# Where the weights of the first two tiles go, and who scales, copies and waits for them

**Trace summary.** One profiled execution on the slowest core, in us unless ns is written; L12 is line 12 of the kernel. 1 busy time (PEld: TensorE's weight loads), 2 busy tenths in 40 slices (PEclk: granted clock), 3 DMA queues, 4 the chain that ended last, 5 costly groups with the idle time before them and its releaser, 6 DMA issues.

```text
span 1422.8 us, 19543 instructions; the slowest of 8 cores (1388.0 to 1422.8 us)
## 1 busy us (share of the span) xinstructions
PE 1282.3 (90%) x6690; PEld 616.4 (43%) x6690; DVE 669.3 (47%) x882; ACT 536.3 (38%) x1017; POOL 192.0 (13%) x300
## 2 busy tenths in 40 slices
PE   2478958999978999989998999999999999999996
PEld 1234423455433445434553445544454445444542
DVE  1226631344395734437345553447345644456335
ACT  1352204453414435242643435342643435242531
POOL 2301100111141301002110111001110201001101
PEclk9977768999989999999999999999999999999999
DMA  9996283896753746335552546444452656434531
GB/s 171 211 129 142 60 89 44 209 211 108 155 179 139 243 181 222 134 134 189 179 208 89 205 152 222 161 154 172 178 208 89 212 177 233 141 126 160 196 118 60
DMA packets 64717, 227.32 MB, mean 160 GB/s; under 512 B 6438, under 2 KB 34156, under 8 KB 46700
## 3 DMA queue, kind: packets, MB, share of 16 engines
q1 hardware_dynamic: 35420, 198.23, 40.7%
q0 software_dynamic: 29200, 27.84, 14.3%
HBM read 216.13 MB, written 37.75 MB: 178 GB/s over the span
## 4 chain that ended last, share of the span: by engine, by line
PE 73%; DVE 13%; DMA 6%; issue 4%; ACT 3%; POOL 0%; DVEq 0%; POOLq 0%; ACTq 0%; SPq 0%
PE ps L513 50%; PE ps L523 15%; DVE arena L882 4%; DMA arena<-w_ada 3%; DMA arena<-w_in 2%; DVE arena L819 1%; DVE arena L887 1%; PE ps L566 1%; PE ps L648 1%; PE ps L634 1%; PE ps L558 1%; PE ps L635 1%; PE ps L641 1%; DVE arena L839 1%; DVE arena L924 1%
## 5 line engine op out<-in xcount | busy, mean ns | idle before, releaser
L513 PE MATMUL ps<-arena 128*128 128x512 bf16 x4096 | 919.7, 386 | 47.1 <-DMA arena<-w_in 19.9
L513 PEld LDWEIGHTS ps<-arena 128*128 128x128 bf16 x4096 | 402.3, 99 | 534.0 <-issue 101.2
L523 PE MATMUL ps<-arena 128*128 128x512 bf16 x1024 | 243.3, 398 | 22.4 <-DVE arena L931 13.8
L523 PEld LDWEIGHTS ps<-arena 128*128 128x128 bf16 x1024 | 102.4, 102 | 157.0 <-issue 62.8
L882 DVE TENSOR_TENSOR arena<-arena 128x1024 f32<-128x1024 f32 (+3 forms) x80 | 99.1, 1239 | 80.4 <-ACT arena L754 74.6
L795 DVE TENSOR_SCALAR arena<-arena 128x1024 bf16<-128x1024 f32 x32 | 31.8, 994 | 115.5 <-POOL arena L983 115.5
L854 DVE SCALAR_TENSOR_TENSOR arena<-arena,ps 128x256 f32<-128x256 f32 x128 | 53.0, 477 | 61.5 <-PE ps L641 61.5
L909 DVE TENSOR_TENSOR arena<-ps,arena 128x512 bf16<-128x512 f32 x64 | 44.1, 689 | 66.2 <-PE ps L513 66.2
L743 ACT ACTIVATE arena<-ps 128x256 bf16<-128x256 f32 x128 | 47.2, 383 | 64.4 <-PE ps L635 64.4
L1007 POOL COPY arena<-arena 128x32 f32<-128x32 f32 x32 | 9.8, 305 | 448.1 <-ACT arena L754 448.1
L819 DVE TENSOR_TENSOR_SCAN arena<-arena 128x512 f32<-128x512 bf16 x32 | 36.6, 1206 | 64.7 <-ACT arena L697 64.7
(11 more groups left out here) (98 smaller groups left out, 1030.5 us busy)
## 6 DMA issues: line engine op xcount, KB each, us to landing
arena<-wscr SPq DMA_DIRECT2D x120, 1024.0 KB, 5.2
arena<-x SPq DMA_DIRECT2D x64, 512.0 KB, 7.2
wscr<-arena SPq DMA_DIRECT2D x20, 1024.0 KB, 9.7
y<-arena SPq DMA_DIRECT2D x32, 512.0 KB, 6.0
arena<-w_in POOLq DMA_DIRECT2D x14, 1024.0 KB, 15.1
arena<-w_ada POOLq DMA_DIRECT2D x6, 1024.0 KB, 34.2
arena<-w_pool_out POOLq DMA_DIRECT2D x2, 1024.0 KB, 15.7
arena<-w_gla_out POOLq DMA_DIRECT2D x2, 1024.0 KB, 12.0
```

The costliest lines, as they stand in the source:

```text
L513: r = eng.matmul(pb, lhsT=sl[:, k, c0:c0 + 128], rhs=rhs[:, k, :], start=(k == 0), stop=(k == 7))
L523: r = eng.matmul(pp[:, cb * 512:(cb + 1) * 512], lhsT=lhs[:, k, s * 128:(s + 1) * 128], rhs=sl[cb][:, k, :], start=(k == 0), stop=(k == 7))
```

**Timings so far.**

- three runs: 1410.98, 1413.98, 1581.06 us; median 1413.98 us
- the profiled execution: 1424.35 us
- its spans: 1388.0 (core 1) to 1422.8 us (core 6)
- core 6: PE, DVE, ACT, POOL busy: 1282.3, 669.3, 536.3, 192.0 us
- core 6: mean granted TensorE clock: 0.955
- HBM read, written by a core: 216.13 MB, 37.75 MB

**Task.**

```python
mod = silu(c) @ w_ada + b_ada                     # w_ada: 1024 x 3072
shift, scale, gate = split(mod, 3)
h = rmsnorm(x, g_norm) * (1 + scale) + shift
pv, pg, q, k, v, gg, a_low, mg_pool, mg_gla = split(h @ w_in)   # w_in: 1024 x 7184
pooled = mean of the last 2, 4, 8 or 16 tokens of pv, by group of 256 channels, minus pv
y_pool = (pooled @ w_pool_group by group) * pool_scale * silu(pg)
log_a = log_sigmoid(a_low @ w_alpha_up + b_alpha) / 16
o = gated linear attention of (q, k, v, log_a), 4 heads, in chunks
y_gla = rmsnorm(o, g_gla_head) * silu(gg)
merged = sigmoid(mg_pool) * (y_pool @ w_pool_out) + sigmoid(mg_gla) * (y_gla @ w_gla_out)
y = rmsnorm(x + gate * (merged @ w_out), g_final)
```

**Modification.** Seven things change.

1. The host lays the weights out in whole blocks: `w_blk[name]` is [128, 4096] f32, one row of 16 KB a partition, where a partition's part of a block was eight rows of 2 KB. The small vectors come as one tensor `cols` of columns, so the eight loads and their transpose go. The two pv blocks come transposed (pvT), so FT and ScalarE's copies of it go. w_pool_group and the al columns come in one piece each.
2. `PAIR` gives every block of the first two tiles a home of its own choice: v0, v1, gat0, gat1, pvT0, pvT1, wo0 and wo1 go into buffers that are not yet or no longer in use (the y tiles, the attention's y, merged, q, v), and their loads are issued as early as those are free; the others stay in the four slots.
3. A block's copy to `wscr` is written at the step where the second tile begins to use it (`FIRST`), not the first tile.
4. The x rows of tile 1 wait for pg1 to have landed.
5. The pool groups go from window 16 down to 2 (`POOL`), in every tile; pg1 and pv1 come ahead of pg0 and pv0.
6. ScalarE's part of up is split: the exponentials behind the scan are a step ux. It stands some steps later in the first two tiles, and right behind up elsewhere.
7. The gate is spread over the partitions by TensorE: VectorE makes eight diagonal matrices (gdg), two f32 matmuls with a matrix of ones (gb) add them up, VectorE copies. wso moves from GpSimd to VectorE and stands earlier, among the last mgg steps.

The core of the diff:

```diff
+PAIR = [("scl0", "s0", ("setup", 0, 0), None, None), ("scl1", "s1", ("setup", 0, 0), None, None),
+        ("shf0", "s2", ("setup", 0, 0), None, None), ("shf1", "s3", ("setup", 0, 0), None, None),
+        ("pg1", "s0", ("ada", 0, 0), ("ada", 0, 0), None), ("pg0", "s1", ("ada", 0, 1), ("ada", 0, 1), None),
+        ("pvT1", "vt0", ("ada", 0, 1), None, None), ("pvT0", "q0", ("ada", 0, 1), None, None),
+        ("v0", "yoA", ("ada", 0, 1), None, None), ("v1", "yoB", ("ada", 0, 1), None, None),
+        ("gat0", "y0", ("ada", 0, 1), None, None), ("gat1", "m0", ("ada", 0, 1), None, None),
+        ("q", "s0", ("pg", 1, 5), ("pg", 1, 5), "pg1"), ("k", "s1", ("pg", 1, 1), ("pg", 1, 1), "pg0"),
+        ("gg0", "s2", ("pv", 1, 5), ("pv", 1, 5), "pv1"), ("gg1", "s3", ("pv", 1, 1), ("pv", 1, 1), "pv0"),
...
+        ("wo0", "vt0", ("S2", 0, 3), ("dS", 0, 3), None),
...
+        ("wgo0", "s2", ("mgp", 1, 7), ("mgp", 1, 7), "mgp1"), ("wo1", "vt1", ("S2", 1, 3), ("dS", 1, 3), None),
...
+FIRST = {"pv1": ("pv", 1, 6), "pv0": ("pv", 1, 2), "pg1": ("pg", 1, 6), "pg0": ("pg", 1, 2), "v0": ("v", 1, 0), "v1": ("v", 1, 0),
+         "q": ("q", 1, 0), "k": ("k", 1, 0), "wo0": ("wo", 1, 0), "wo1": ("wo", 1, 0)}
...
+POOL = [6, 7, 4, 5, 2, 3, 0, 1]
...
-    out = [("pg", 0, j) for j in range(4)]
-    out += [("XP", 1, s) for s in range(NSUB)] + [("XF", 1, 0)]
-    out += [("pg", 0, j) for j in range(4, 8)] + [("al", 0, 0), ("pg", 1, 0), ("up", 0, 0), ("pg", 1, 1)]
-    out += [("FT", 0, 0), ("pg", 1, 2), ("pg", 1, 3), ("FM", 0, 0), ("FT", 0, 1), ("pg", 1, 4), ("pg", 1, 5), ("FM", 0, 1)]
-    out += [("pv", 0, 0), ("pv", 0, 1), ("pg", 1, 6), ("pv", 0, 2), ("pv", 0, 3), ("pg", 1, 7)] + [("pv", 0, j) for j in range(4, 8)]
+    out = [("pg", 0, j) for j in POOL]
+    out += [("al", 0, 0)] + [("XP", 1, s) for s in range(NSUB)] + [("XF", 1, 0), ("FM", 0, 0), ("FM", 0, 1), ("up", 0, 0)]
+    out += [("pg", 1, 6), ("pg", 1, 7), ("FM", 0, 2), ("pg", 1, 4), ("FM", 0, 3), ("pg", 1, 5), ("ux", 0, 0)]
+    out += [("pv", 0, 6), ("pv", 0, 7), ("pg", 1, 2), ("pg", 1, 3), ("pv", 0, 4), ("pv", 0, 5), ("pg", 1, 0), ("pg", 1, 1)]
+    out += [("pv", 0, j) for j in POOL[4:]]
...
-    out += [("v", 1, 0), ("al", 1, 0), ("v", 1, 1), ("up", 1, 0), ("v", 1, 2), ("v", 1, 3)]
+    out += [("v", 1, 0), ("al", 1, 0), ("v", 1, 1), ("up", 1, 0), ("v", 1, 2), ("v", 1, 3), ("ux", 1, 0)]
...
-        if f == 32:
-            out.append(("gbc", 0, 0))
+        if f == 24:
+            out.append(("gdg", 0, 0))
+        if f == 27:
+            out.append(("gb", 0, 0))
+        if f == 53:
+            out.append(("wso", 0, 0))
...
+        if f == 60:
+            out.append(("wsg", 0, 0))
+        if f == 62:
+            out += [("wso", 0, 1), ("wsg", 0, 1)]
...
-        if j in (2, 6):
-            out.append(("wso", 0, j // 4))
...
+                elif step == "ux":
                     w.wait_ge(S["g_scan"], 4 * (ti + 1))
...
+                elif step == "wso":
+
+                    sl, there = place_of("wo%d" % i, 0)
+                    w.wait_ge(S[there[0]], there[1])
+                    w.wait_ge(S["e_gb"], 1)
+                    g5 = gate_bc[:, i * 512:(i + 1) * 512]
+                    eng.tensor_tensor(out=sl, in0=sl, in1=g5.unsqueeze(1).to_broadcast([128, 8, 512]), op=ALU.mult).then_inc(S["w_so"], 1)
...
+                elif step == "load" and ti == 0:
+                    name, key, _, used, kept = PAIR[i]
+                    if used:
+                        w.wait_ge(S["m_" + used[0]], done(*used))
+                    if kept:
+                        w.wait_ge(S[copied[kept][0]], copied[kept][1])
+                    eng.dma_start(out=home[key].rearrange("p k n -> p (k n)"), in_=dr["w_blk"][NAMES.index(name)]).then_inc(S[landed[name][0]], 16)
...
+                    if ti == 1:
+
+                        w.wait_ge(S[landed["pg1"][0]], landed["pg1"][1])
                     eng.dma_start(out=xt[n % 2], in_=dr["x"][r0:r0 + 128, :]).then_inc(S["d_x%d" % (n % 2)], 16)
```

More of the change, by code:

```diff
@@ L214, in tile_steps @@
     if nxt:
[L215 removed]
+        out += [("up", ti + 1, 0), ("ux", ti + 1, 0)]
     out += [("wo", ti, s) for s in range(1, NSUB)]
@@ L235, in steps @@
         out += [("fin", NT - 1, s), ("ys", NT - 1, s)]
-    users = {}
+    behind = {}
+    for n, (_, _, step, _, _) in enumerate(PAIR):
+        behind.setdefault(step, []).append(("load", 0, n))
     blocks = stream(NT)
[L239 to L245, removed]
-        else:
-            key = {5: ("S2", 1, 3), 4: ("wgo", 1, 7)}[slot_of(n)]
-        users.setdefault(key, []).append(n)
+    for m, (name, ti) in enumerate(blocks):
+        if m < 6:
+            step = ENTER[TURN[m]][0]
+        else:
+            kind, i = BLAST[blocks[m - 6][0]]
+            step = (kind, blocks[m - 6][1], i)
+        behind.setdefault(step, []).append(("load", 1, m))
     full = []
@@ L251, in steps @@
         full.append(st)
[L252 to L255, removed]
+        full += behind.get(st, [])
     return full
 def stream(NT):
[L261 to L276, removed]
+    return [(b, ti) for ti in range(2, NT) for b in USE]
 def psum_turns(order):
@@ L340, in build_nc @@
     din("x", [NTOK, D])
[L341 to L347, removed]
-    din("w_alpha_up", [16, 512])
[L349 to L353, removed]
+    din("cols", [128, 54])
+    din("w_blk", [len(NAMES), 128, 4096])
+    din("w_al", [128, 128])
+    din("w_pool_group", [128, 2048])
+    din("w_alpha_up", [16, 512])
     din("g_final", [D])
@@ L356, in build_nc @@
     scr = nc.dram_tensor("wscr", [len(USE), 128, 8 * 512], BF16, kind="Internal").ap()
-    src_view = {nm: dr[nm].rearrange("(k p) n -> p k n", p=128) for nm in ("w_in", "w_pool_out", "w_gla_out", "w_out", "w_ada")}
-    gscr = nc.dram_tensor("gscr", [D], F32, kind="Internal").ap()
     order = steps(NT)
@@ L362, in build_nc @@
     blocks = stream(NT)
[L363 to L364 removed]
+    place = {b: m for m, b in enumerate(blocks)}
     landed, copied = {}, {}
     count = {}
[L368 to L376 removed]
+    for name, home, _, _, _ in PAIR:
+        count["d_in_" + home] = count.get("d_in_" + home, 0) + 16
+        landed[name] = ("d_in_" + home, count["d_in_" + home])
+    for st in order:
+        for name in USE:
+            if FIRST[name] == st:
+                key = "d_keep_" + HOME[name]
+                count[key] = count.get(key, 0) + 16
+                copied[name] = (key, count[key])
     with ExitStack() as es:
@@ L471, in done, with place_of @@
             return number[(kind, ti, i)]
+        def place_of(name, ti):
+            if ti < 2:
+                return home[HOME[name]], landed.get(name)
+            m = place[(name, ti)]
+            return slots[TURN[m % 6]], ("d_w%d" % TURN[m % 6], 16 * (m // 6 + 1))
         def own(ti):
@@ L503, in block_in @@
                     w.wait_ge(S["w_so"], int(name[2]) + 1)
-                return slots[slot_of(n)]
+                return sl
             def columns(kind, ti, j, blk, rhs):
@@ L649, in tensor @@
                     r.then_inc(S["m_oTp"], 1)
+                elif step == "gb":
+                    w.wait_ge(S["k_diag"], 1)
+                    bank_free("gb", 0, 0)
+                    pb = ps1("gb", 0, 0, 2)
+                    for h in range(2):
+                        r = eng.matmul(pb[:, h * 512:(h + 1) * 512], lhsT=onesf, rhs=diag[:, 4 * h:4 * h + 4, :].rearrange("p c n -> p (c n)"),
+                                       start=True, stop=True)
+                    r.then_inc(S["m_gb"], 1)
                 elif step == "wpo":
@@ L910, in vector @@
                 elif step == "wsg":
-                    nb = place[("wgo%d" % i, 0)]
-                    w.wait_ge(S[landed[nb][0]], landed[nb][1])
-                    sl = slots[slot_of(nb)].rearrange("p (k two) n -> p k two n", two=2)
+                    sl, there = place_of("wgo%d" % i, 0)
+                    w.wait_ge(S[there[0]], there[1])
+                    sl = sl.rearrange("p (k two) n -> p k two n", two=2)
                     for par in range(2):
```

307 lines of the change are left out of this document (136 added, 171 removed), and 7 rows, old and new, of tables (BLAST, PAIR).

**After the run.** New time over old: 0.9629, so faster.

The changed kernel takes 1359.45 us (median of four runs, 1358.33 to 1359.96), the kernel before 1410.98 us in the same comparison (three runs, 1410.09 to 1413.98). The ratio is **0.9629 [0.961, 0.9648]**: 3.7% faster, some 52 us. The forecast was 1352 us. Runs in a second, slower state, as that of 1581.06 us, are left out of every ratio and median from here on.

The account below looks back on a forecast made before the run. Matmuls bound the kernel where TensorE is busy; the loss was idle in the first two tiles and the clock. +1 - 34 - 5 - 11 + 2 - 15 = -62 us off the 1413.98 median gives 1352 us, range 1320 to 1394.

Parts of the forecast that it names:

- The start: Up to the end of tile 0's pg, first al and tile 1's XP (78 us): +1 us; -5 with faster blocks.
- Rival A: Start: x gets next to nothing until q0 drains, x(1,3) at 110 us, +43, 1394 us; chance 0.08.
- the rule of the Trainium skill on packets: DMA engines alternate between queues packet by packet, so longer q0 packets leave x less: +1 becomes anything up to +43.
- 78 to 213 us: Up to kTp of tile 0: waits on weights and exp chain, FT transposes and cold restart go: -34 us.
- 15 us more: 78 to 213 us: other end of that step, with 2.4 GHz all along, 320 matmuls 46 ns shorter each.
- The cores that set the median lose to the same waits: Whole kernel: reason to take the -62 us, reckoned on the profiled execution's core 6, off the median, giving 1352 us.
- 213 to 258 us: ScalarE evicts v(1,2) and v(1,3) while VectorE scans, no longer behind its exponentials: -5 us.
- 258 to 464 us: Scaling of w_out leaves GpSimd, which held VectorE: -11 us; TensorE spreads the gate by two f32 matmuls: +2.
- The steady tiles: Reversed pool groups shorten five waits before kTp, 9 us, and slow matmuls behind, 6 more: -15 us, near end -9.
- B: Clock rival: 262 ns a matmul goes on to the end of the pair on the slowest core, +41, 1393 us; chance 0.12.
- C: The wait comes back: queued blocks take 15.1 us each, q and k land 23 us too late, 1375 us; chance 0.10.
- D: Slower: whole rows cast at a fraction of the rate; 1532 us at 20 us a block; chance 0.05.

Follow-up runs that it names:

- run 2: Changed kernel with weight blocks stored in short rows again (2 KB read, 1 KB written), the wait on pg1 kept: ratio 0.9562 to the kernel before.
- run 1: Changed kernel without the wait of tile 1's x rows on pg1: ratio 0.9485 to the kernel before, 1335.7 us.
- run 4: Changed kernel with both no wait of tile 1's x on pg1 and short block rows: ratio 0.953 to the kernel before.
- run 7: Changed kernel with v0, v1, q and k loaded later, homes unchanged: ratio 0.9731 to the kernel before.
- run 8: Changed kernel with ux directly behind up again in the first two tiles: ratio 0.9715 to the kernel before.
- run 9: Changed kernel with w_out scaled on GpSimd again at its old, late steps, the gate still by TensorE: ratio 0.9709 to the kernel before.
- run 10: Changed kernel with w_out scaled on GpSimd, but at the new, earlier steps: ratio 0.965 to the kernel before.
- run 6: Changed kernel with all block copies written at the first tile's use again: ratio 0.9629 to the kernel before.

**Why the prediction was right or wrong, step by step.**

The direction and about the size of the whole came as forecast: some 52 us by the ratio (54.5 off the 1413.98 that the sum started from), where 62 were reckoned. The parts did not all come so, and errors hid each other.

**The start was mis-sized: +17 instead of +1.** Pg came at 49.8 us, near the 48 forecast, and stood from 62 until 85.5 instead of until 69. The step that failed is "an x tile lands 8.5 us after its issue beside other traffic". That row is a median over transfers beside short packets; here the second x tile of a pair was awaited for 18.1 us, and tile 1's last was squared at 83.7 us, not 68. Rival A had the mechanism, but put it at +43: x was squeezed, not starved. Its sign, tile 1's XP after 85 us, is what the trace shows (93.4). The prediction weighed the rule of the Trainium skill on packets and gave A a chance of 0.08; run 2 agrees with the rule, worth 9 us here, and run 1 shows that the added wait, which the sum had costed by its landing time alone, is worth 20. They overlap, as run 4 shows.

**78 to 213 us: on core 6 -50 instead of -34, on core 5 -37.** After the start's end at 95.4 us kTp follows 85.6 us later, where the forecast had 100. On core 6 the difference is the clock: 262 ns a matmul was carried over, and 217 came; that end stood in the text as "15 us more". On core 5, which ran at 217 ns already, kTp stood 122 us behind the start's end, and the -34 is about right. Of its terms, run 7 brings back 14 us (12.9 in waits, where core 6 before had 14.2 for q and 4.7 for v1), run 8 7.0 up to kTp (of 9.4); FT was not undone by itself. VectorE's pooling, taken as 0 of 0 to 5, held TensorE up 0.4 us. That kTp came at 181 us, next to the forecast 179, is luck: the start is 16 us later than reckoned and the stretch behind it 14 us shorter, and nothing about either step is proved by that landmark.

**"The cores that set the median lose to the same waits"** holds for the waits, but not for the sum. It was made on core 6 and came within 3 us of it (-65 against -62). But core 6 reached kTp 13.4 us after core 5, by its slower matmuls, and the runs that set the median end where core 5 does. There the change is worth 52 us, much as on the medians: against the sum 16 less at the start, 3 more up to kTp, 8.5 more in the two stages behind it, 5 less in the steady tiles.

**213 to 258 us: -10 instead of -5.** The step that was named, ux, is right, and its price too low: the sum took the wait of the earlier trace rows alone, and not the matmuls behind it. Core 5 before, and core 4 after, where the wait is gone:

```profile
226.55 14.93 PE L513 MATMUL ps<-arena 128*128 128x512 bf16 x56 [6.65 <-ACT arena L714]
```

```profile
198.99 13.98 PE L524 MATMUL ps<-arena 128*128 128x512 bf16 x64
```

The wait is 6.65 us, and the 56 matmuls behind it take 2.7 us more than at the pace of the other row: 9.3 of the 9.5 us. On core 6 it is 5.3 us of wait and the slow pace, which reaches to 235 us there.

**258 to 464 us: -12 to -13 for -9.** The size is near, and run 9 gives 11 of it back; no VectorE instruction of 8 us stands near wgo. But the sum put the 11 us down to the engine, with the place as its cover, and by run 10 the engine is 3.6 of it and the place 7. The gate's f32 matmuls took 1.72 us for the 2 taken. The copies cost nothing that shows, as run 6 says.

**The steady tiles: -10 instead of -15.** Both terms of the sum came. The wait at kTp fell by 8.7 us for the 9 reckoned (1.1 us each, as in tile 2), and the slow matmuls behind it, "6 more", are gone, 6.5 us by the timelines: core 6 before, and core 4 after, in a tile each.

```profile
988.58 1.40 PE L613 MATMUL ps<-arena 128*128 128x128 bf16 x16 [2.93 <-DVE arena L839]
989.77 4.99 PE L523 MATMUL ps<-arena 128*128 128x512 bf16 x16
```

```profile
776.39 3.62 PE L534 MATMUL ps<-arena 128*128 128x512 bf16 x16
```

What the sum left at nothing is "Tile 2 to 7's waits at wo stay". The waits do stay, but the matmuls behind some of them became slower. Core 6 before in tile 3, and core 4 after in tile 3 and at the last wo:

```profile
781.69 4.90 PE L523 MATMUL ps<-arena 128*128 128x512 bf16 x16 [3.43 <-DVE arena L931]
```

```profile
726.52 6.49 PE L534 MATMUL ps<-arena 128*128 128x512 bf16 x16 [3.43 <-DVE arena L953]
...
1332.09 15.66 PE L534 MATMUL ps<-arena 128*128 128x512 bf16 x64 [2.16 <-DVE arena L948]
```

In tile 2 the same 16 went from 5.06 to 6.50 us, and the last 64 took 13.97 us before: 4.7 us are lost there together. Over the eight cores the stage from O2 to the end fell by 13.0 us in the median (899.2 to 886.2); core 4's 888.9 is the longest. Why these matmuls became slower was not tried.

B, C and D did not come: beyond 260 us only matmuls behind a wait are slow on core 4, no wait on w_blk stands past 100 us, and a block took 6.6 us of q0's engines (2824 us by 16 by 26.6).

**What to carry to other kernels.**

A wait that holds one queue's transfers back to give another's way has a price that its landing time doesn't show: find what the held data release, and whether the shielded transfer gets any faster (here it did not, for 20 us). Where a load waits in an in-order queue, read what stands behind it before moving what it waits for. Price a wait of TensorE with the matmuls behind it: here one of 6.65 us cost 9.3. And make the sum on the core whose span is that of the median run, not on the slowest of one profiled execution: compare a landmark, such as kTp, over all the cores first.

**What the runs showed of the hardware.**

The length of a row in one queue changes how fast the other queue's transfers end: with rows of 8 KB written instead of 1 KB, blocks take 13% less engine time (2824 against 3228 us), and x beside them comes up to 10 us later (32.54 against 22.53). The whole-row cast, feared as rival D, is the faster one here.

After the change the cores agree far better: spans within 9.3 us where they were within 34.8, and a granted clock from 100 to 213 us of 1.00 on all eight, where they had 0.74 to 0.95. In that stretch TensorE was busy 108 of 113 us on core 4, and 91 of 113 on core 5 before. Why cores 6 and 7 had the least clock there before was not settled.
